# Alternating heads, row tiles and written-out layers in a hybrid decoder trunk

**Profiler page.** The page is one execution under the profiler, slowest core; times in us unless marked ns, Lnnn a source line. Parts: engine busy times, 40 slices in busy tenths (PEclk is TensorE's granted clock), DMA queues, the critical chain, the costliest instruction groups (busy, mean ns, idle before and its releaser), DMA issues.

```text
span 2647.8 us, 63674 instructions
## 1 busy us (share of the span) xinstructions
PE 2541.5 (96%) x24404; PEld 2420.5 (91%) x24404; DVE 1341.4 (51%) x1928; ACT 704.2 (27%) x1250; POOL 1387.8 (52%) x1187
## 2 busy tenths in 40 slices
PE   6999999999999999999999999999999999999996
PEld 6889899899899999999888998998988999999996
DVE  7535446356356633346664463463563565333465
ACT  4323223223232211112342232232231422111122
POOL 6446355255356655556662552553544566555564
PEclk9999999999999999999999999999999999999998
DMA  5222122122136322212421221221312453222122
GB/s 189 64 67 90 45 85 91 38 95 70 46 123 208 104 88 87 87 58 85 130 76 45 91 81 38 95 72 42 107 54 80 131 181 100 87 89 87 58 83 95
DMA packets 84534, 234.37 MB, mean 89 GB/s; under 512 B 12176, under 2 KB 16032, under 8 KB 83312
## 3 DMA queue, kind: packets, MB, share of 16 engines
q1 hardware_dynamic: 61488, 179.29, 22.3%
q10 hardware_dynamic: 19296, 39.66, 4.2%
q0 software_dynamic: 3552, 12.56, 1.4%
HBM read 199.48 MB, written 31.98 MB: 87 GB/s over the span
## 4 chain that ended last, share of the span: by engine, by line
PE 79%; DVE 8%; PEld 4%; ACT 3%; issue 3%; POOL 1%; DMA 1%; DVEq 0%; SPq 0%; ACTq 0%; PEldq 0%; POOLq 0%
PE psP L676 44%; PE psQ L676 15%; PE psQ L738 8%; PEld psP L676 3%; PE psQ L1004 2%; PE psQ L731 2%; PEld psQ L676 1%; PE psQ L977 1%; PE psP L994 1%; PE psP L738 1%; DVE BIG L1762 1%; PE psP L988 1%; PE psQ L969 1%; ACT BIG L1220 1%; DVE BIG L1638 1%
## 5 line engine op out<-in xcount | busy, mean ns | idle before, releaser
L519 POOL TENSOR_SCALAR WS<-W 128x512 fp32r<-128x512 f32 (+1 forms) x396 | 301.8, 762 | 685.5 <-PEq L670 389.5
L676 PE MATMUL psP<-HH,WS 128*128 128x272 f32 x2400 | 525.7, 304 | 12.9 <-DVE HL L1556 6.8
L676 PE MATMUL psP<-BIGR 128*128 128x272 f32 x3360 | 468.3, 290 | 6.6 <-PE psQ L676 3.6
L676 PEld LDWEIGHTS psP<-BIGR 128*128 128x128 f32 x3360 | 437.3, 189 | 11.6 <-issue 8.6
L676 PE MATMUL psP<-HH,WR 128*128 128x272 f32 x2144 | 446.8, 290 | 0.0
L676 PE MATMUL psP<-HL,WS 128*128 128x272 f32 x2144 | 446.6, 290 | 0.0
L521 POOL TENSOR_TENSOR WR<-W,WS 128x512 fp32r<-128x512 f32 x284 | 401.1, 1412 | 23.7
L676 PEld LDWEIGHTS psP<-HH,WS 128*128 128x128 f32 x2400 | 375.8, 190 | 32.1 <-issue 14.3
L676 PE MATMUL psQ<-BIGR,WS 128*128 128x272 f32 x2848 | 388.7, 288 | 1.5 <-DVE BIGR L1556 1.4
L676 PEld LDWEIGHTS psQ<-BIGR,WS 128*128 128x128 f32 x2848 | 367.9, 188 | 3.1 <-DVE BIGR L1556 2.9
L676 PEld LDWEIGHTS psP<-HL,WS 128*128 128x128 f32 x2144 | 340.9, 191 | 0.0
(11 more groups left out here) (297 smaller groups left out, 3344.9 us busy)
## 6 DMA issues: line engine op xcount, KB each, us to landing
W<-in_w_stage SPq DMA_DIRECT2D x88, 512.0 KB, 3.6
W<-in_w_f SPq DMA_DIRECT2D x88, 512.0 KB, 3.6
W<-in_w_gate SPq DMA_DIRECT2D x48, 512.0 KB, 4.0
W<-in_w_f SPq DMA_DIRECT2D x88, 256.0 KB, 2.6
gates_waiting<-GB ACTq DMA_DIRECT2D x48, 272.0 KB, 4.0
W<-in_w_br SPq DMA_DIRECT2D x48, 256.0 KB, 2.7
BIG<-gates_waiting ACTq DMA_DIRECT2D x36, 272.0 KB, 3.9
W<-in_w_out SPq DMA_DIRECT2D x16, 512.0 KB, 3.6
```

The costliest lines, as they stand in the source:

```text
L519: pool.tensor_scalar(high, src, 1.0, 0.0, ALU.mult, ALU.add).then_inc(high_part[q], 1)
L676: mm = pe.matmul(out[:, a, 0:HT], a_, x_[:, a * HT:(a + 1) * HT], start=(first and n == 0), stop=(last and n == 2))
```

**Starting point.**

| what | before |
|---|---|
| median of the runs | 2654.09 us |
| profiled execution, its own time | 2649.46 us |
| span in the profile | 2647.8 us |
| granted TensorE clock, mean | 0.99 |
| PE busy | 2541.5 us (96%) |
| VectorE, GpSimd, ScalarE busy | 51%, 52%, 27% |
| chain that ended last | PE 79%, DVE 8%, PEld 4%, ACT 3%, issue 3% |
| longest waits of PE in total | 18.1 us for DVE L1762; 17.6 us for POOL L521 (once, at the start) |

**Computes.**

```python
for l in range(DEPTH):                               # DEPTH = 2
    h = rmsnorm(x, norm_mix[l])
    u_a, u_b, u_c, u_g = split(h @ w_in[l])          # three branches and the gates
    o_a, shift, wkv = rwkv7(u_a, ...)                # 8 heads x 64, two per stage
    #   w: w0 + tanh(wl) @ w2, a: a0 + al @ a2, g: sigmoid(gl) @ g2   (ranks 64, 64, 128)
    o_b, ret = retention(q, k, v, ...)               # 4 heads x 128: S = S * decay + k^T v
    o_c, hg = hgrn2(q, lf, k, v, ...)                # 4 heads x 128: S = diag(f) S + k^T v
    p = einsum('btcw,cwd->btcd', stack([o_a, o_b, o_c]), w_branch[l])
    x = x + sum(sigmoid(u_g) * p) @ w_out[l]
    gt, up = split(rmsnorm(x, norm_ffn[l]) @ w_ffn_in[l])
    x = x + (silu(gt) * up) @ w_ffn_out[l]
y = rmsnorm(x, norm_final)                           # and the new states of every layer
```

**Patch.**

- TensorE, `w` and `a` rank products: only the 64 rows that are not zero in the weights are multiplied, the two issued in turn on rows 0 to 63 and 64 to 127; the gate's rank product is moved behind the second tile's projection, and ScalarE's square ahead of that product's copy.
- TensorE, per-sample RWKV-7 products (XT and the samples' part of A_out): the two heads alternate.
- Samples' key-values: the keys and values stand a second time on rows 32 to 63 (two more small ScalarE copies for each branch); the first four samples are multiplied from rows 0 to 31, the last four from rows 32 to 63, and GpSimd's masked values are 64x512 in place of 32x1024.
- One of three filler steps between C's key tokens and its key-values is moved behind the samples' key-values.
- The layers are Python loops; what the last one prepared for a next layer is left out.
- At a layer's end VectorE's last additions to x alternate with the sums of squares; the output y is stored in four pieces, each behind its two tiles, after the two small stores.

```diff
-            with pe.Fori(0, DEPTH) as l:
+            for l in range(DEPTH):              (on all five engines)
...
+                    def pair_ranks():
+                        banks = [wait_free(pe, l, ph, turn, use) for use in ("zw", "za")]
+                        for a in range(2):
+                            for n, b in enumerate(banks):
+                                q = slice(HD * n, HD * n + HD)
+                                mm = pe.matmul(b[:, a, 0:HT], LWJ[q, n], TW[q, a * HT:(a + 1) * HT], start=True, stop=True)
+                                if a:
+                                    mm.then_inc(fullof(ph, ("zw", "za")[n]), 1)
...
-                    square(l, ph, turn, "zw", LWJ[:, 0], TW)
-                    square(l, ph, turn, "za", LWJ[:, 1], TW)
+                    pair_ranks()
+                    project(l, ph, turn, "B1")
                     square(l, ph, turn, "zg", LWJ[:, 2], TG)
-                    project(l, ph, turn, "B1")
...
-                    for h in range(2):
-                        q = slice(HD * h, HD * h + HD)
-                        for s in range(DEC_B):
+                    for s in range(DEC_B):
+                        for h in range(2):
+                            q = slice(HD * h, HD * h + HD)          (XT; A_out alike)
...
-                            mm = pe.matmul(b[:, a], KTK[n][0:DEC, SEQ:SEQ + P], VMB[n][0:DEC, a * 512:(a + 1) * 512],
+                            q = slice(DEC * a, DEC * a + DEC)
+                            mm = pe.matmul(b[:, a], KTK[n][q, SEQ:SEQ + P], VMB[n][q],
...
-                    fill(80, 83)
+                    fill(80, 82)
                     key_values("C", UC[:, 3 * TOK:])
                     sample_key_values("C")
+                    fill(82, 83)
...
+                        act.activation(U_[DEC:2 * DEC, 3 * TOK + SEQ:3 * TOK + SEQ + P], b[0:DEC, 1, 0:P], ACT.Copy)
...
+                        act.activation(KTK[n][DEC:2 * DEC, SEQ:SEQ + P], b[0:DEC, 1, 0:P], ACT.Copy, **scale)
...
-                    copy(l, ph, turn, "zg", halves(T[2]), pair(ps[PSUM_TURNS.place(ph, "zg")]))
                     act.wait_ge(S["kkr"], it1)
                     act.activation(T[4], T[3], ACT.Square).then_inc(S["sq"], 1)
+                    copy(l, ph, turn, "zg", halves(T[2]), pair(ps[PSUM_TURNS.place(ph, "zg")]))
...
-                add_outputs(1)
+                add_output(1, 0)
                 for k in range(4, KD):
+                    if k < KD - 1:
+                        add_output(1, k - 3)
                     add_square(2 * l + 2, k, k % 2)
-                for k in range(4, KD):
+                for k in range(4, KD) if l < DEPTH - 1 else ():
                     plain_low(l + 1, k)
...
-            sp.dma_start(OUT["y"], H[:]).then_inc(out_sems["y"], 16)
+            for k in range(0, KD, 2):           (behind the two small stores)
+                sp.wait_ge(h_ready, DEPTH * KD + k + 2)
+                sp.dma_start(OUT["y"][:, k:k + 2], H[:, k:k + 2]).then_inc(out_sems["y"], 16)
```

More of the change, by code:

```diff
@@ L210, in trunk @@
         PARC = sb("PARC", DEPTH * STAGES, 3)
-        LPAR = sb("LPAR", DEPTH + 1, 2 * KD + 2)
+        LPAR = sb("LPAR", DEPTH, 2 * KD + 2)
         SHIN = sb("SHIN", DEPTH * STAGES, 3, DEC_B)
@@ L294, in trunk @@
         at[0] = AR_AT
-        ATT, KTK, SS, VMB, OSB, OSQ = ({n: carve(w) for n in "BC"} for w in (TOK, 5 * P, 4 * P, DEC_B * P, TOK, TOK))
+        ATT, KTK, SS, VMB, OSB, OSQ = ({n: carve(w) for n in "BC"} for w in (TOK, 5 * P, 4 * P, 4 * P, TOK, TOK))
         SS = {n: v.rearrange("p (a b) -> p a b", b=P) for n, v in SS.items()}
@@ L392, in _ @@
             sp.dma_start(PAR[:], A["par"]).then_inc(par_loaded, 16)
-            for dst, n in ((X, "x"), (K["mean128"], "mean128"), (K["eps"], "eps"), (LPAR[:, 0:DEPTH], "lpar"), (SHINL, "shinl")):
+            for dst, n in ((X, "x"), (K["mean128"], "mean128"), (K["eps"], "eps"), (LPAR, "lpar"), (SHINL, "shinl")):
                 sp.dma_start(dst[:], A[n]).then_inc(first_loaded, 16)
@@ L415, in _ @@
             sp.sem_inc(sp_go, 1)
-            with sp.Fori(0, DEPTH) as l:
+            for l in range(DEPTH):
                 for p, use in enumerate(NEXT[:2]):
@@ L483, in _ @@
                     second_matrix(i)
-                for t in range(2):
-                    load(l + 1, "lora", 0, f"t{t}", A["w_lora"][bass.ds(l * (2 - 2 * DEPTH) + (2 * DEPTH - 2 + t), 1)])
+                for t in range(2) if l < DEPTH - 1 else ():
+                    load(l + 1, "lora", 0, f"t{t}", A["w_lora"][2 * l + 2 + t:2 * l + 3 + t])
                 sp.sem_inc(sp_go, 1)
@@ L489, in _ @@
                     second_matrix(i)
-            sp.wait_ge(h_ready, (DEPTH + 1) * KD)
-            sp.dma_start(OUT["y"], H[:]).then_inc(out_sems["y"], 16)
             sp.wait_ge(S["shout"], DEPTH * STAGES)
@@ L496, in _ @@
             sp.dma_start(OUT["shl"], SHOUTL[:]).then_inc(out_sems["shl"], 16)
-            sp.wait_ge(out_sems["y"], 16)
+            for k in range(0, KD, 2):
+                sp.wait_ge(h_ready, DEPTH * KD + k + 2)
+                sp.dma_start(OUT["y"][:, k:k + 2], H[:, k:k + 2]).then_inc(out_sems["y"], 16)
+            sp.wait_ge(out_sems["y"], 16 * KD // 2)
             sp.wait_ge(out_sems["sh"], 16)
@@ L544, in _ @@
             pool.sem_inc(pool_go, 1)
-            with pool.Fori(0, DEPTH) as l:
+            for l in range(DEPTH):
                 for half in range(2):
@@ L560, in sample_values @@
                         wait_emptied(pool, l, ph, turn, f"{n}_vt")
-                        pool.tensor_tensor(blocks(VMB[n][0:DEC], P), bc(v[0:DEC, SEQ:SEQ + P], 1, DEC_B),
-                                           bc(K["maskd"][0:DEC], 2, P), ALU.mult).then_inc(S[f"{n}_vm"], 1)
+                        pool.tensor_tensor(blocks(VMB[n][0:2 * DEC], P), bc(v[0:2 * DEC, SEQ:SEQ + P], 1, DEC_B // 2),
+                                           bc(K["maskd"][0:2 * DEC], 2, P), ALU.mult).then_inc(S[f"{n}_vm"], 1)
                     def add_level(n):
@@ L655, in _ @@
                         split_weights("ffn2", i, f"t{t}", 512)
-                rank_halves(l + 1)
+                if l < DEPTH - 1:
+                    rank_halves(l + 1)
         @block.tensor
@@ L923, in stage @@
                     b = job("XT")
-                    for h in range(2):
-                        q = slice(HD * h, HD * h + HD)
-                        for s in range(DEC_B):
+                    for s in range(DEC_B):
+                        for h in range(2):
+                            q = slice(HD * h, HD * h + HD)
                             mm = pe.matmul(b[q, 0, 4 * s:4 * s + 4], SD[q, HD * s:HD * s + HD], WQ[0][q, 8, 4 * s:4 * s + 4],
@@ L1196, in high_h @@
                     high(HH[:, k], NT[k % 2])
-            with act.Fori(0, DEPTH) as l:
+            for l in range(DEPTH):
                 norm(l, "norm1")
@@ L1469, in _ @@
                 high_rows(1, 0)
-                act.wait_ge(lp_ready, l + 2)
+                if l < DEPTH - 1:
+                    act.wait_ge(lp_ready, l + 2)
                 for k in range(4):
@@ L1473, in _ @@
                     act.wait_ge(x_ready, X_READY + l * 2 * KD + KD + k + 1)
-                    plain_rows(k)
+                    if l < DEPTH - 1:
+                        plain_rows(k)
                     square(2 * l + 2, k, k % 2)
@@ L1505, in _ @@
             step(dve.memset(PARC[:], 0.0))
-            step(dve.memset(LPAR[:, DEPTH], 0.0))
             step(dve.memset(XM[:, 2, TOK:TOKP], 0.0))
@@ L1591, in shift @@
                 return dve.tensor_copy(last[:, :, 1:1 + DEC_B], up[:, 0:n, 1 + SEQ + 4:UPW:5])
-            with dve.Fori(0, DEPTH) as l:
+            for l in range(DEPTH):
                 norm(l, LP[:, 0:KD], ROWS["H1"], HL1, l * 16 + 16)
@@ L1979, in _, with add_output @@
                 gated(FF_T // 2 - 1, True)
-                def add_outputs(half):
-                    for o in range(4):
-                        add_to_x("ffn2", half, f"o{o}", 4 * half + o)
+                def add_output(half, o):
+                    add_to_x("ffn2", half, f"o{o}", 4 * half + o)
                 dve.sem_inc(dve_go, 1)
@@ L1989, in _ @@
                 low_rows(1, 0, (0,))
-                add_outputs(0)
+                for o in range(4):
+                    add_output(0, o)
                 low_rows(1, 0, (1,))
                 clear_sum()
-                layer_params(l + 1)
+                if l < DEPTH - 1:
+                    layer_params(l + 1)
                 for k in range(4):
                     low_rows(1, k + 1)
-                    plain_low(l + 1, k)
+                    if l < DEPTH - 1:
+                        plain_low(l + 1, k)
                     add_square(2 * l + 2, k, k % 2)
@@ L2015 @@
     "eps": (3,), "lnhalf": (1,), "cos": (TOK,), "sin": (TOK,), "reset": (TOK,), "mnr": (2, 128),
```

(4 more changed lines are left out.)

**Forecast.** TensorE was taken to bound the kernel, busy for 96% of the span at a granted clock of 0.99. Gains of 14 + 10 + 2 + 4 + 6.5 - 1, about 36 us of 2654, gave 2618 us, range 2600 to 2636.

**Effect.** The edit saved 0.74% of the run time.

| | before | changed |
|---|---|---|
| median | 2653.45 us (4 runs, 2648.11 to 2654.24) | 2631.77 us (4 runs, 2626.17 to 2638.49) |
| profiled execution, its own time; span | 2649.46; 2647.8 us | 2638.49; 2636.8 us |
| mean granted TensorE clock of that execution | 0.99 | 0.986 |
| PE busy | 2541.5 us | 2531.3 us |
| chain that ended last | PE 79%, DVE 8% | PE 81%, DVE 5% |

The ratio is 0.9926, with a 95% interval of 0.9904 to 0.9948: the kernel became about 20 us faster. A later set on one chip gave 2630.66 against 2650.41 us, the same ratio, 0.9926 (0.9899 to 0.9952). The changed kernel's runs spread more than those of before, and they follow the granted clock: 2638.49 us at 0.986, 2634.18 at 0.988, 2629.37 at 0.989, 2626.17 at 0.991.

What follows compares the result with a forecast made beforehand.

Steps and rivals of the forecast that it cites:

- samples' key-values on rows 0 to 31 and 32 to 63 overlap: Sample key-values of the branches: alternating the two row groups saves about 0.9 us a pair, 16 pairs, 14 us.
- alternating heads in the per-sample RWKV-7 products: XT and A_out, 1.75 and 1.60 us head by head: about 1.05 us alternated, 1.25 us for each of eight stages, 10 us.
- rank products halved: Two thirds of 2.91 us could halve, 1 us a stage; VectorE's chain ends there too, so 2 of 8 us counted.
- passage between the layers: Layer boundary: 5.03 us of TensorE issue, which a written-out layer should mostly avoid, 4 us.
- tail: Kernel's end: interleaving sums of squares with additions should give 2.5 us, storing y in pieces 4 us.
- more copies, less filler ahead of C's key-values: Ahead of C's key-values: more ScalarE copies and one filler step less could cost 1 us in all.
- Row groups overlap: Sample key-values: alternating row groups evidently overlap, 0.23 us a record against 0.48 on one set of rows.
- The strongest contrary case: Row groups sharing 128 columns do not overlap, VectorE waits return, C's key-values stall 2 us a stage; about 2660 us; slower 0.03.
- A product that gets shorter in a stage should shorten the stage: All stages: TensorE, busy 96%, sets the time, so shorter products shorten the stage unless another engine's chain ends there simultaneously.

**Why the prediction was right in sum and wrong in its parts.**

The forecast was 2618 us with a range of 2600 to 2636; 2631.77 us lies inside, near the upper end, and the direction was right. The sum had 36 us of gain; about 20 came, and the width of the range covers the rest. The main cause of the measured gain is TensorE's shorter sample products: with these alone the kernel went from 2649.05 to 2638.26 us (ratio 0.9951, 13 us). By the parts run alone, the main cause of the shortfall is the written-out layers: with the reordered tail they were to give 10.5 us, and alone the two gave nothing (2652.58 us, ratio 1.0012), since the body of the layers grew by about 10 us in the trace. The rank products, counted as 2 us of gain, cost about 3 alone.

| step of the forecast | forecast, us | measured |
|---|---|---|
| samples' key-values on rows 0 to 31 and 32 to 63 overlap | 14 | 16 pairs x 0.85 = 13.6 in the trace |
| alternating heads in the per-sample RWKV-7 products | 10 | 8 stages x (0.72 + 0.72) = 11.5 in the trace |
| rank products halved | 2 | about 3 slower, alone (ratio 1.0011) |
| passage between the layers | 4 | 23.7 to 19.4 us there, 4.3 |
| tail | 6.5 | 27.6 to 20.35, 7.2 |
| body of the written-out layers | no term | about 10 slower, alone, in the trace |
| more copies, less filler ahead of C's key-values | -1 | -1.7: waits of 0.1 to 0.4 us a stage |
| half clock | no term | 8 more lost with the shorter products alone; about 3 more in the whole change, leaving out the tail |

The clock moves the times of single runs by more than several of these terms, so it helps to take it out. The span of a run times its mean granted clock is an estimate of its length at full clock, and the rest of the span is lost to the clock. Means over all the runs of a kernel, in us:

| kernel | mean clock | lost to the clock | length at full clock |
|---|---|---|---|
| before (24 and 10 runs) | 0.989 | 29.8 and 30.2 | 2618.0 and 2618.5 |
| shorter sample products alone | 0.986 | 38.0 | 2597.2 |
| written-out layers and tail alone | 0.989 | 28.4 | 2622.4 |
| rank products alone | 0.988 | 30.7 | 2619.5 |
| the whole change (4 and 4 runs) | 0.989 | 30.3 and 28.9 | 2600.1 and 2600.7 |
| the whole change, three filler steps a stage between the samples' output products | 0.994 | 15.7 | 2601.5 |

- **Row groups overlap: right.** It was read from one comparison in the trace of before, four records of 512 columns in 1.91 us on one row group against eight in 1.87 us on two. The key-values went from 1.91 to 1.06 us. The strongest contrary case, that row groups sharing all 128 columns do not overlap, did not happen. For the per-sample products the forecast set 1.05 us in place of 1.75 and 1.60 without showing how; 1.03 and 0.88 came. The Trainium skill ("TensorE: Matmul & The Clock Gate", Part 3: Packing small matmuls) states that matmuls on different row groups run at the same time, and the trace agrees: 1.91 to 1.06 us.
- **"A product that gets shorter in a stage should shorten the stage": this step failed for half of the gain.** The products shrank by 25 us and, with them alone, the time by 13. At full clock 21 us came; 3.8 us became waits of TensorE for VectorE ahead of C's output, 0.47 us a stage. Another 8 us went into the clock, whose loss rose from 30 to 38 us. The stretches at half clock stand behind the eight samples' outputs, 1.9 us of products of four columns, while PE shows no idle time. In the kernel before the first two stages ran those stretches at 1.00, behind the same products; why shorter products elsewhere in the stage bring the fall there more often is not shown. The Trainium skill ("TensorE: Matmul & The Clock Gate", section "HAM oscillation") names idle gaps between bursts of matmuls as what lets the clock fall. Here it fell to 0.72 over a stretch with PE busy for 6.00 of 6.00 us, and for this kernel the measurement decides.
- **Half clock, no term: a small part of the shortfall, and a gain left lying.** Over the runs the whole change loses as much to the clock as the kernel before, 29 to 30 us. Leaving out the tail, where TensorE is mostly idle (10 us of the loss before, 7 in the changed kernel), it loses about 3 us more. With three filler steps a stage put between the samples' output products, the changed kernel went from 2630.66 to 2618.06 us; its length at full clock stayed, 2600.7 and 2601.5 us, and the loss fell from 28.9 to 15.7 us. So that gain is the clock's alone. Behind those products the clock fell at 6 of 16 places in the profile of the kernel before, at 12 and 9 in two profiled executions of the changed kernel, of 2638.49 and 2634.22 us, and at none with the filler between; each fall costs 1.7 us (0.81 over 9 us). So where it falls is not fixed by the program alone. The same move in the kernel before was not tried.
- **Rank products, 2 us: wrong in sign.** The forecast saw that VectorE's chain ends at the same place. It missed that the reordering lengthens that chain: ScalarE's copy of the gate's product, now made behind the second tile, stands between its square and its table load, 2.53 us in place of 2.16. With the rank products changed alone, the way from VectorE's first large operation of a stage to ScalarE's exponential ahead of the score products grew by 2.4 us over the eight stages, about the 3 us that were measured. TensorE's 0.8 us a stage shortened nothing.
- **Passage, 4 us, and tail, 6.5 us: right where they were read, wrong for the program.** The forecast took what is saved at the two places as saved in the whole, and had no term for the body of a written-out layer. With these parts alone the tail took 20.4 us and the 5.03 us of issue were gone, but the kernel was no faster (2652.58 against 2649.05 us, ratio 1.0012). Of the 10 us that came back in the body by the two traces, about 4 are a slower start and slower FFN loops and 1.9 one wait in layer one; the rest is not accounted for. The clock is not the reason, 28 us lost against 30. With the layers left as loops in the changed kernel the ratio was 0.9923, beside 0.9926 with them written out, each to within 0.003; at full clock the loops were 5 us shorter. So nothing speaks for a net gain from writing them out, and what it is in the written-out program that costs time stays open.
- **Copies and filler, 1 us: about right.** C's key-values wait for ScalarE, 0.1 to 0.4 us a stage, 1.7 us in all. The output behind them no longer waits for VectorE, as it does with the shorter products alone: the moved filler step covers it.

In time the parts run alone do not add up to the whole: 13 faster, 3 slower and 3 slower against 20 faster together. At full clock they nearly do: 20.8 shorter, 4.4 and 1.5 longer make 14.9 us, against 17.8 us for the whole change, and the moved filler step, which was not tried alone, brings the waits ahead of C's key-values and output from 3.8 to 1.7 us. The rest of the gap in time is the clock: its loss over the whole span grows by 8 us with the shorter products alone and not in the whole change. Why is open.

**What to carry to other kernels.**

Where TensorE is the bound and its busy share is near 100%, look at the granted clock of each stretch, before and after, and over several runs: a busy engine can be at half clock, and one profiled execution can sit at the end of the scatter. Here dense filler put between small products, and not behind them, was worth 12.6 us. A shorter product pays only up to the point where another engine's chain ends; ahead of such a point, look at what the reordering does to that chain. Test a change of loop form by itself, and over the whole program: what vanishes at a loop's edge can come back in the body.

**What the runs showed of the hardware.**

- TensorE's clock fell from 2.4 to 1.2 GHz for stretches in which it was busy throughout: 0.72 on average over 195 to 201 us, behind 16 records of four columns. The same 24 filler records took 4.38 us there and 3.00 us at full clock. In the kernel before, the same products and the same filler ran at 1.00. Spreading the small products among dense ones raised the mean clock of the program from 0.989 to 0.994 over the runs, with the same work.
- The clock explains most of the spread between runs of one kernel: 2626.17 us at 0.991 to 2638.49 us at 0.986, and span times clock is 2599 to 2601 us in all four. The kernel before spread less, 0.986 to 0.990 over 24 and 10 runs.
- Two row groups of 32 rows each that feed the same 128 output columns overlap almost fully, 1.91 to 1.06 us for the pair.
- Where the layer loop turns from layer one to layer two, TensorE stood for 5.03 us in issue; with the rest of the change around that loop it was 4.99 us, and with the layers written out it was gone. The 48 records behind the wait took 9.0 us in both of these kernels, and 48 such records a little later 6.0 us.
